# One level of Strassen's scheme in the gate and up products of an FFN

**Profile.** The page is one execution under the profiler, slowest core; times in us unless marked ns, Lnnn a source line. Parts: engine busy times, 40 slices in busy tenths (PEclk is TensorE's granted clock), DMA queues, the critical chain, the costliest instruction groups (busy, mean ns, idle before and its releaser), DMA issues.

```text
span 1493.5 us, 23891 instructions
## 1 busy us (share of the span) xinstructions
PE 1421.8 (95%) x9976; PEld 1310.6 (88%) x9976; DVE 588.3 (39%) x1038; ACT 476.6 (32%) x717; POOL 663.1 (44%) x284
## 2 busy tenths in 40 slices
PE   6998979989999999999999988899899999999998
PEld 6885656989999999999988655679899999999998
DVE  3457567232222222222435576641422222222223
ACT  4325466332222222222332444642422222222221
POOL 4535237355444444444553525444444444444441
PEclk9999999999999999999999999879999999999999
DMA  7200011032222222222211001011222222222221
GB/s 217 74 19 14 1 57 57 29 105 85 86 85 84 84 84 84 84 84 84 74 59 62 11 4 51 7 57 46 68 85 85 85 84 84 82 78 79 77 77 64
DMA packets 82477, 102.32 MB, mean 69 GB/s; under 512 B 6636, under 2 KB 69552, under 8 KB 82416
## 3 DMA queue, kind: packets, MB, share of 16 engines
q1 hardware_dynamic: 79752, 100.45, 21.0%
q10 hardware_dynamic: 2664, 1.02, 0.3%
HBM read 98.10 MB, written 3.36 MB: 68 GB/s over the span
## 4 chain that ended last, share of the span: by engine, by line
PE 84%; DVE 9%; ACT 2%; POOL 2%; issue 1%; DMA 1%; ACTq 0%; SPq 0%; DVEq 0%
PE ps L1565 21%; PE ps L1562 21%; PE ps L1561 21%; PE ps L1544 3%; PE ps L1794 3%; PE ps L1545 3%; PE ps L1546 3%; PE ps L1506 3%; PE ps L1774 3%; POOL rs L648 2%; DVE hs_lo L1089 1%; DVE r_tok L1128 1%; PE ps L1658 1%; DVE tm L1237 1%; PE ps L1751 1%
## 5 line engine op out<-in xcount | busy, mean ns | idle before, releaser
L1561 PE MATMUL ps<-hs_hi,w_hi 128*128 128x288 f32 x1728 | 483.7, 295 | 13.9 <-DVE hs_lo L1089 13.8
L1562 PE MATMUL ps<-hs_lo,w_hi 128*128 128x288 f32 x1728 | 483.2, 295 | 0.0
L765 POOL TENSOR_TENSOR w_lo<-raw,w_hi 128x2048 fp32r<-128x2048 f32 x60 | 277.0, 4616 | 314.5 <-ACT w_hi L1052 314.5
L1565 PE MATMUL ps<-hs_hi,w_lo 128*128 128x288 f32 x1728 | 371.7, 297 | 0.0
L1561 PEld LDWEIGHTS ps<-hs_hi,w_hi 128*128 128x128 f32 x1728 | 326.5, 189 | 16.7 <-issue 10.8
L1562 PEld LDWEIGHTS ps<-hs_lo,w_hi 128*128 128x128 f32 x1728 | 326.8, 189 | 0.0
L1565 PEld LDWEIGHTS ps<-hs_hi,w_lo 128*128 128x128 f32 x1728 | 278.4, 189 | 0.0
L648 POOL TENSOR_TENSOR rs<-ms,mhalf 128x8 f32<-128x8 f32 (+5 forms) x66 | 140.1, 2124 | 231.4 <-DVE ms L1215 82.5
L1430 DVE TENSOR_TENSOR xT<-ps,xT 128x576 f32<-128x576 f32 x192 | 145.4, 758 | 218.4 <-PE ps L1565 218.3
L1562 PE MATMUL ps<-act_lo,w_hi 128*128 128x288 f32 x704 | 195.7, 294 | 0.0
L1561 PE MATMUL ps<-act_hi,w_hi 128*128 128x288 f32 x704 | 195.5, 292 | 0.1
(11 more groups left out here) (190 smaller groups left out, 1784.8 us busy)
## 6 DMA issues: line engine op xcount, KB each, us to landing
raw<-in_w_gate SPq DMA_DIRECT2D x22, 1024.0 KB, 5.3
raw<-in_w_up SPq DMA_DIRECT2D x22, 1024.0 KB, 5.3
raw<-in_w_down SPq DMA_DIRECT2D x22, 1024.0 KB, 4.8
raw<-in_w_in SPq DMA_DIRECT2D x10, 1024.0 KB, 5.5
raw<-in_w_o SPq DMA_DIRECT2D x8, 1024.0 KB, 4.9
x_tm<-in_x_prompt SPq DMA_DIRECT2D x4, 512.0 KB, 4.9
out_y_prompt<-x_tm SPq DMA_DIRECT2D x8, 256.0 KB, 2.3
raw<-in_w_q_up SPq DMA_DIRECT2D x2, 768.0 KB, 4.3
```

The source lines that it names most:

```text
L765: pool.tensor_tensor(w_lo[:, k % 2, :], raw[:, n % 2, :], w_hi[:, k % 2, :].bitcast(F32), ALU.subtract).then_inc(lo_split, 1)
L1561: pe.matmul(bank(u, cols=HALF), hi, x_hi[:, k, cols], start=first, stop=False)
L1562: pe.matmul(bank(u, cols=HALF), hi, x_lo[:, k, cols], start=False, stop=False)
L1565: ins = pe.matmul(bank(u, cols=HALF), lo, x_hi[:, k, cols], start=False, stop=last)
```

**Starting point.**

| quantity | before |
| --- | --- |
| median of 3 runs | 1483.93 us |
| the profiled execution's own time | 1495.29 us |
| its span | 1493.5 us |
| mean granted TensorE clock | 0.982 |
| TensorE busy | 1421.8 us, 95% of the span, 9,976 matmuls |
| VectorE busy | 588.3 us, 39% |
| ScalarE busy | 476.6 us, 32% |
| GpSimd busy | 663.1 us, 44% |
| chain that ended last, by engine | PE 84%, DVE 9%, ACT 2%, POOL 2% |

**Computes.**

```python
D_MODEL, D_FF, DEPTH = 1024, 2816, 2          # 512 + 64 tokens

def hybrid_layer(x, ...):
    h = rms_norm(x, p['g_mix'])
    ...                                       # latent attention and gated MLP, merged
    x = x + merged @ p['w_o']
    h2 = rms_norm(x, p['g_ffn'])
    x = x + (jax.nn.silu(h2 @ p['w_gate']) * (h2 @ p['w_up'])) @ p['w_down']
    return x, c_kv, k_r, v_rows
```

**Change tried.** The gate and up blocks of pairs 1 to 10 (the loop) are no longer computed as eight products of half tiles (two feature halves, two token halves, two halves of the contraction) but as seven products of sums of them. VectorE builds four weight sums per block (`w_sum`) and, once per layer, four sums of the normalised x with GpSimd's difference (`x_sum`, `pool` part). ScalarE and GpSimd split three quarters of the raw block (into new buffers `w_hi_a`, `w_lo_a`) and the four sums. The seven products share four PSUM banks, and VectorE combines them in seven evictions (`evict`); the multiplication by rb and the hidden product become operations of their own in SBUF. The loads of the next layer's small tensors are issued at the end of a layer's FFN. The x sums lie in the place of the hidden value's high and low parts.

```diff
+PRODUCTS = ["P1", "P6", "P5", "P7", "P4", "P2", "P3"]
+EVICTIONS = ["p1", "u2", "u3", "c22", "c21", "c11", "c12"]
...
-                if l + 1 < DEPTH:
-                    small(l + 1)
                 n0 = L["body_slots"][0]
...
                 load(n, by_f(n), down_src[FPAIRS - 1])
+                if l + 1 < DEPTH:
+                    sp.wait_ge(sums_added, SUMS * (l + 1))
+                    small(l + 1)
...
-                root(l, "r2", NT)
-                w_low(L["ffn_in"][1])
+                for k in range(KT // 2):
+                    if k == 1:
+                        root(l, "r2", NT)
+                    if k >= 2:
+                        pool.wait_ge(t_lo_done, KT // 2 * l + k - 1)
+                    pool.tensor_tensor(x_sums[:, k % 2, 0, :], xT[:, k, HALF:TOK], xT[:, k, 0:HALF], ALU.subtract
+                                       ).then_inc(x_differed, 1)
+                    if k == 1:
+                        w_low(L["ffn_in"][1])
...
+                                for e, (src, cols) in enumerate((a_1, a_2)):
+                                    pool.wait_ge(hi_a_split, i * (2 * len(STRASSEN)) + (c + e + 1))
+                                    pool.tensor_tensor(by_block(w_lo_a[:, k % 2, cols]), src,
+                                                       by_block(w_hi_a[:, k % 2, cols].bitcast(F32)), ALU.subtract
+                                                       ).then_inc(lo_a_split, 1)
+                                pool.wait_ge(hi_split, i * 6 + (k + 1))
+                                pool.tensor_tensor(w_lo[:, k % 2, :], sums_flat, w_hi[:, k % 2, :].bitcast(F32),
+                                                   ALU.subtract).then_inc(lo_split, 1)
...
+                        for src, cols in quarters(n):
+                            act.activation(by_block(w_hi_a[:, k % 2, cols]), src, ACT.Copy).then_inc(hi_a_split, 1)
+                        act.wait_ge(sums_added, i * (4 * len(STRASSEN)) + (SUMS * l + 4 * (j + 1)))
+                        act.activation(w_hi[:, k % 2, :], sums_flat, ACT.Copy).then_inc(hi_split, 1)
...
+                def x_sum(k):
...
+                    dve.wait_ge(x_differed, no + 1)
+                    dve.tensor_scalar(t1, t1, g_1, None, ALU.mult).then_inc(x_summed, 1)
...
+                    dve.scalar_tensor_tensor(out=t2, in0=x_22, scalar=g_2, in1=t1, op0=ALU.mult, op1=ALU.subtract
+                                             ).then_inc(x_summed, 1)
...
+                    dve.tensor_tensor(t_lo[:, :, k, :], x_sums[:, k % 2, :, :], t_hi[:, :, k, :].bitcast(F32), ALU.subtract
+                                      ).then_inc(t_lo_done, 1)
+                def w_sum(n, raw_no, split_no, added):
...
+                    dve.tensor_tensor(s1, a_21, a_22, ALU.add).then_inc(sums_added, 1)
+                    dve.tensor_tensor(s3, a_21, a_11, ALU.subtract).then_inc(sums_added, 1)
...
+                    dve.tensor_tensor(s2, s1, a_11, ALU.subtract).then_inc(sums_added, 1)
...
+                    dve.tensor_tensor(s4, a_12, s2, ALU.subtract).then_inc(sums_added, 1)
+                x_sum(0)
                 r_by_token(l, "r2", L["ss2"], 2 * l + 2)
...
+                x_sum(1)
...
                 for f in range(2):
...
+                x_sum(2)
+                x_sum(3)
...
+                def evict(b, dst, off):
...
+                    ready("P1")
+                    dve.tensor_copy(p1, bank(b.a, cols=HALF)).then_inc(S["ffn_out"], 1)
+                    ready("P6")
+                    made("p1")
+                    dve.tensor_tensor(u2, bank(b.b, cols=HALF), p1, ALU.add).then_inc(S["ffn_out"], 1)
+                    ready("P7")
+                    dve.tensor_tensor(u3, bank(b.b, cols=HALF), p1, ALU.add).then_inc(S["ffn_out"], 1)
...
+                    ready("P3")
+                    dve.tensor_tensor(c_12, bank(b.c, cols=HALF), u2, ALU.add).then_inc(S["ffn_out"], 1)
+                    made("c12")
+                def hidden(no):
+                    for f in range(2):
+                        dve.wait_ge(gate_done, no + f)
+                        dve.tensor_tensor(hid[:, f, :], hid[:, f, :], gate[:, f, :], ALU.mult).then_inc(hid_ready, 1)
+                    for f in range(2):
+                        dve.wait_ge(act_hi_done, no + f)
+                        dve.tensor_tensor(act_lo[:, f, :], hid[:, f, :], act_hi[:, f, :].bitcast(F32), ALU.subtract
+                                          ).then_inc(act_lo_done, 1)
...
                     for s in range(2):
                         g, d, u = L["body"][s]
+                        evict(g, gate, off)
                         for f in range(2):
-                            gate_in(f, g[f], off)
-                        dve.wait_ge(S["ffn_out"], off[1] + g[1][0].freed[1])
+                            dve.tensor_tensor(gate[:, f, :], gate[:, f, :], rb[:, :], ALU.mult).then_inc(gate_scaled, 1)
+                        n = n0 + 3 * s + 2
+                        w_sum(n, i * 48 + 16 * (n // 2 + 1), i * 6 + (slots.raw[n] - 1),
+                              i * (4 * len(STRASSEN)) + (SUMS * l + 8 * s + 4))
                         down(d, off)
-                        for f in range(2):
-                            hidden(f, u[f], off, i * 4 + (pairs + 3 + 2 * s + f))
+                        n = n0 + 3 * s + 3
+                        w_sum(n, i * 48 + 16 * (n // 2 + 1), i * 6 + slots.raw[n],
+                              i * (4 * len(STRASSEN)) + (SUMS * l + 8 * s + 8))
+                        evict(u, hid, off)
+                        hidden(i * 4 + (pairs + 3 + 2 * s))
...
+                pe.wait_ge(t_lo_done, KT // 2 * (l + 1))
...
+                def product(u, weights, k_w, x, first):
+                    (hi, lo, c), (x_hi, x_lo) = weights, x
+                    for k in range(KT // 2):
+                        w = slice(c + k * P, c + (k + 1) * P)
+                        start = first and k == 0
+                        for a_w, x_k in ((hi, x_hi), (hi, x_lo), (lo, x_hi)):
+                            ins = pe.matmul(bank(u, cols=HALF), a_w[:, k_w, w], x_k(k), start=start, stop=False,
+                                            skip_group_check=True)
+                            start = False
+                    ins.then_inc(full, 1)
...
+                def block(b, k_w, off, lo_a, lo_all):
...
+                    pe.wait_ge(lo_a_split, lo_a)
+                    free_in_turn(b.a)
+                    product(b.a, a_part(0), k_w, x_part(0, 0), True)
+                    pe.wait_ge(lo_split, lo_all)
+                    free_in_turn(b.b)
+                    product(b.b, w_sum(1), k_w, x_sum(1), True)
+                    free_in_turn(b.c)
+                    product(b.c, w_sum(0), k_w, x_sum(0), True)
+                    made("u2")
+                    product(b.b, w_sum(2), k_w, x_sum(2), False)
+                    free_in_turn(b.d)
+                    product(b.d, a_part(2), k_w, x_sum(3), True)
+                    made("p1")
+                    product(b.a, a_part(1), k_w, x_part(1, 0), False)
+                    made("c22")
+                    product(b.c, w_sum(3), k_w, x_part(1, 1), False)
```

More of the change, by code:

```diff
@@ L67, in __init__ @@
         self.done = done
+STRASSEN = [(s, j) for s in range(2) for j in (0, 2)]
+PRODUCTS = ["P1", "P6", "P5", "P7", "P4", "P2", "P3"]
+EVICTIONS = ["p1", "u2", "u3", "c22", "c21", "c11", "c12"]
+class Block:
+    def __init__(self, ring):
+        done, out = ring.done, ring.values["ffn_out"]
+        self.done = {name: done + j + 1 for j, name in enumerate(PRODUCTS)}
+        self.out = {name: out + j + 1 for j, name in enumerate(EVICTIONS)}
+        self.a, self.b, self.c, self.d = (ring.place(("ffn_out", self.out[name])) for name in ("c11", "u3", "c12", "c21"))
+        ring.done += len(PRODUCTS)
+        ring.values["ffn_out"] += len(EVICTIONS)
+        self.end = Mark(ring.done)
 class Ring:
@@ L104, in mark, with place, repeat @@
         return Mark(self.done)
+    def place(self, freed):
+        u = Unit(len(self.units), None, self.before(), freed)
+        self.units.append(u)
+        return u
     def skip(self):
         self.units.append(Unit(len(self.units), self.done, None, self.before()))
-    def repeat(self, first, times):
-        body = self.units[first:]
+    def repeat(self, first, done, value, times):
+        body, sem = self.units[first:], "ffn_out"
         size = len(body)
-        sem = body[0].freed[0]
         assert size % 8 == 0 and all(u.freed[0] == sem for u in body)
-        per = len({u.freed[1] for u in body})
+        turns, per = self.done - done, self.values[sem] - value
         for t in range(1, times):
             for u in body:
-                self.units.append(Unit(len(self.units), u.done + size * t, self.before(),
+                self.units.append(Unit(len(self.units), u.done and u.done + turns * t, self.before(),
                                        (sem, u.freed[1] + per * t)))
```

(150 more changed lines are left out.)

40 lines of the change are left out of this document (33 added, 7 removed).

**Estimate beforehand.** TensorE was taken as the limit, busy for all 120.00 us of a window in layer 0's FFN. The sum was 1484 - 63 + 10 + 22 = 1453 us; the forecast was 1452 us, range 1431 to 1475.

**Effect.** New time over old: 1.133, so slower.

The changed kernel takes 1678.91 us (median of ten runs, 1667.15 to 1700.23) where the kernel before takes 1485.73 us (ten runs on the same chip). The ratio is 1.133, 95% interval 1.126 to 1.139: 13% slower, where 1452 us had been forecast.

A forecast was written before the change was run, and what follows sets the result against it.

The forecast's parts named there:

- The saving in matmuls: Gate and up blocks of pairs 1 to 10: 84 matmuls of 0.131 us instead of 96, 63 us saved over two layers.
- The waits in the loop: At block boundaries TensorE waits 0.25 us for VectorE, which needs some 4.5 us against 4.7 allowed; 10 us in all.
- Too much VectorE work: Rival in the follow-ups: VectorE's amount of in-order work makes TensorE wait; with GpSimd starting later, 1660 us or more.
- The slower branch: GpSimd's in-order chain brings weight sums' low parts 2 us late to each of 40 blocks: 1523 us; slower, chance 0.06.
- The fixed costs: Per layer, 8 us for x sums ahead of the loop and 3 us at its end; 22 us in two layers.
- The 3 us before the last down block: At each layer's end, 3 us because the hidden values all come after the last product.

**Why the prediction was wrong.**

The prediction was 1452 us (its terms add up to 1453): 63 us of matmuls saved, 10 us lost to waits in the loop and 22 us in fixed costs. The kernel became 13% slower, 1678.91 against 1485.73 us. The main cause is the overlap of VectorE's weight sums with GpSimd: both operands of a sum lie in SBUF, and beside a GpSimd operation that reads SBUF a sum of 0.69 us takes up to 2.9 in the loop and 4.9 at its end. VectorE reaches the evictions late, TensorE stands idle twice a pair (3.38 and 2.75 us), and its granted clock falls to the lower level behind each gap. With GpSimd's low parts and gate products only moved behind the sums the kernel took 1522.73 us, 156 us less, with all work still done.

- **The saving in matmuls: right.** With the loop's sums cut to a few columns, the loop ran without a gap at 34.96 us a pair, where 37.92 was the time before and 34.6 the forecast: 20 pairs give 59 us, against 63 predicted.
- **The waits in the loop: the step that failed.** The prediction gave each block 0.25 us, because VectorE would need "some 4.5 us" after a block boundary against 4.7 allowed. That counted its sums at about the size they have alone. In the trace after, VectorE needs 5.9 us for the four sums behind a down block and 7.1 behind a gate block (2.6 each, undisturbed). The loss is 9.4 us a pair over the loop without gaps (44.36 less 34.96), 188 us in 20 pairs where 10 had been given. Of 9.4 us, 6.1 are gaps; the rest is the clock, 0.92 between 420 and 700 us against 1.00.
- **The warning was in the rows of before.** The prediction itself named a 3.06 us VectorE operation where 0.81 is usual "beside GpSimd", and charged it to the layer's start only. It did not ask which new VectorE operations read two SBUF operands while GpSimd reads. In the loop of before the evictions had one operand in PSUM and went through at 0.76 us beside GpSimd; the sums have none there. The Trainium skill states on the page "SBUF — State Buffer", section "Who interferes with whom", that a VectorE instruction with two SBUF inputs contends with a GpSimd instruction that reads SBUF; it calls the ports that they share an exclusive lock and says that the order of issue decides which of the two blocks. The traces here agree: a sum that started 0.14 us after a GpSimd subtraction ended 0.55 us after that subtraction's end, at 2.89 us. No run moved an operand of the sums to PSUM, so that the place of the operands decides is read from the rows and not tested by itself.
- **Too much VectorE work was not the reason.** With whole sums in the loop and no GpSimd operation beside them (low parts behind the sums, gate products of 16 of 576 columns) a pair took 34.96 us, as with hardly any sums, and the kernel stood at 0.994 (0.990 to 0.999) of the time before. VectorE was busy some 60% of that loop, and its extra operations hid.
- **The slower branch named the wrong engine.** The prediction let the time end slower if GpSimd's in-order chain brought the low parts late. In the loop of the changed kernel TensorE waits only for VectorE, not for a low part.
- **The fixed costs: right in kind, too small.** With the loop's sums cut to a few columns, leaving out the x sums as well took the kernel from 1463.09 to 1433.40 us, and from 0.989 to 0.966 of the time before: 30 or 33 us, about 15 to 17 us a layer where 8 had been given. The term left out that the x sums of the second tile stand in front of pair 0's gate evictions (TensorE waits 6.2 us for them), that the loop's first block then comes 5.8 and 1.7 us late, and that the clock falls to 0.74 to 0.84 around these gaps. The 3 us before the last down block were right: TensorE's weight loads stood 3.19 us there.

Put together for layer 0, from the first addition to x of the output projection to the last addition of the last down block (starts in the timelines of VectorE): before 475.8 us; the change with no x sums and hardly any weight sums 446.9; with x sums 466.3; with whole weight sums, undisturbed in the loop and with small gate products, 472.0; with whole gate products beside the second sums 491.1; as changed 567.7. The 5.7 us between 466.3 and 472.0 are an overlap too: the last sum of the layer took 4.92 us beside GpSimd's low part for the last down block, and TensorE waited 3.69 us and then ran at the lower clock. The largest step, 76.6 us, is the overlap that moving GpSimd's work removed; the kernel lost in one layer by it more than twice what the matmuls saved.

**What to carry to other kernels.**

When work is moved to VectorE, look at where its operands lie and at what GpSimd does in the same microseconds: sums of two SBUF operands cost no time in the loop while GpSimd was kept off them, and 9 us a pair when it was not. Price an engine in front of a wait by its time beside its neighbours, not by its time alone, and let GpSimd wait where its result has slack. A gap of TensorE can cost about half as much again as its length, when the clock falls behind it.

**What the runs showed of the hardware.**

A VectorE sum of 128x512 float32 from SBUF took 0.68 to 0.69 us alone and 1.5 to 2.9 us beside GpSimd in the loop, up to 4.92 beside a longer subtraction; an eviction with one operand in PSUM took 0.76 us either way, and a sum beside ScalarE reading the same block 0.68. Two tensors in SBUF are not the only case: an operation of the x sums that reads one SBUF tensor and a value for each partition took 2.48 us beside a GpSimd subtraction and 0.36 at the median. GpSimd pays too: a 512-column subtraction took 1.73 us on average in the changed kernel's loop and 1.29 with GpSimd moved behind the sums, a gate product 1.81 in the changed kernel and 1.44 before. Behind gaps of 3.38 and 2.75 us matmuls ran at 1.2 GHz for some 3 us; in the kernel with GpSimd behind the sums, gaps of 1.5 us in the loop left the clock at 1.00. In the changed kernel a gap of 1.81 us at the start of layer 0's FFN was followed by some 3 us at 1.2 GHz as well.
